# Layer 1 of a two-layer decoder: weight buffers, VectorE's order and norm matmuls rearranged

**Profile.** One profiled execution on the slowest core, in us unless ns is written; L12 is line 12 of the kernel. 1 busy time (PEld: TensorE's weight loads), 2 busy tenths in 40 slices (PEclk: granted clock), 3 DMA queues, 4 the chain that ended last, 5 costly groups with the idle time before them and its releaser, 6 DMA issues.

```text
span 1008.0 us, 15504 instructions; the slowest of 8 cores (1002.6 to 1008.0 us)
## 1 busy us (share of the span) xinstructions
PE 953.5 (95%) x6594; PEld 908.1 (90%) x6594; DVE 508.9 (50%) x795; ACT 416.6 (41%) x738; POOL 60.4 (6%) x77
## 2 busy tenths in 40 slices
PE   5969999999999999999999999999989998899996
PEld 4767778999899999999999999999767898899996
DVE  5386875438553321233333332539653306688865
ACT  5754454533432222222221122327245544667662
POOL 0000000210000000000000000110223213000001
PEclk9989999999999999999999999999899997899999
DMA  9931004420422222222222221245111222778773
GB/s 272 324 101 41 16 18 164 162 84 22 137 71 78 84 85 84 85 76 73 82 84 85 84 74 53 100 142 167 63 64 53 73 87 82 230 237 244 235 237 100
DMA packets 33575, 114.77 MB, mean 114 GB/s; under 512 B 3851, under 2 KB 5771, under 8 KB 33035
## 3 DMA queue, kind: packets, MB, share of 16 engines
q1 hardware_dynamic: 32211, 111.32, 34.5%
q10 hardware_dynamic: 1296, 2.47, 0.7%
HBM read 113.05 MB, written 0.72 MB: 113 GB/s over the span
## 4 chain that ended last, share of the span: by engine, by line
PE 83%; DVE 6%; ACT 4%; DMA 3%; SPq 2%; issue 1%; POOL 1%; POOLq 0%; DVEq 0%; ACTq 0%
PE PP L522 19%; PE PP L526 19%; PE PP L524 18%; PE PP L576 10%; PE PP L577 4%; PE PP L561 3%; DMA MT<-in_mem_tok 2%; PE PP L690 1%; SPq L1799 1%; PE PP L919 1%; PE PP L920 1%; PE PP L921 1%; PE PP L719 1%; DVE WL L1320 1%; PE PP L600 1%
## 5 line engine op out<-in xcount | busy, mean ns | idle before, releaser
L1320 DVE TENSOR_TENSOR WL<-WR,WH 128x1024 fp32r<-128x1024 f32 (+2 forms) x178 | 212.9, 1201 | 183.6 <-ACT WH L972 183.1
L972 ACT ACTIVATE WH<-WR 128x1024 fp32r<-128x1024 f32 (+2 forms) x178 | 179.5, 1014 | 67.6 <-DMA WR<-in_w 67.5
L522 PE MATMUL PP<-HH,WH 128*128 128x296 f32 (+1 forms) x880 | 200.8, 305 | 3.1 <-DVE GT L1623 2.4
L526 PE MATMUL PP<-HH,WL 128*128 128x296 f32 (+1 forms) x880 | 198.9, 303 | 0.0
L524 PE MATMUL PP<-HL,WH 128*128 128x296 f32 (+1 forms) x880 | 198.7, 303 | 0.0
L522 PEld LDWEIGHTS PP<-HH,WH 128*128 128x128 f32 x880 | 145.4, 190 | 5.5 <-DVE WL L1320 2.7
L524 PEld LDWEIGHTS PP<-HL,WH 128*128 128x128 f32 x880 | 145.8, 190 | 0.6
L526 PEld LDWEIGHTS PP<-HH,WL 128*128 128x128 f32 x880 | 145.1, 190 | 0.6
L576 PE MATMUL PP<-H,WH 128*128 128x352 f32 x352 | 102.5, 370 | 6.1 <-DVE WL L1320 3.5
L577 PE MATMUL PP<-H,WL 128*128 128x176 f32 x352 | 88.7, 252 | 0.0
L524 PE MATMUL PP<-IL,WH 128*128 128x296 f32 x352 | 76.7, 299 | 0.0
(11 more groups left out here) (194 smaller groups left out, 1391.7 us busy)
## 6 DMA issues: line engine op xcount, KB each, us to landing
WR<-in_w SPq DMA_DIRECT2D x172, 512.0 KB, 4.1
WR<-in_w SPq DMA_DIRECT2D x16, 384.0 KB, 3.5
XS<-in_x SPq DMA_DIRECT2D x8, 512.0 KB, 11.5
XT<-in_x_tok SPq DMA_DIRECT2D x8, 512.0 KB, 19.3
X<-in_slots ACTq DMA_DIRECT2D x8, 296.0 KB, 7.5
MR<-in_mem SPq DMA_DIRECT2D x2, 1024.0 KB, 13.7
WR<-in_w SPq DMA_DIRECT2D x6, 192.0 KB, 2.3
MT<-in_mem_tok SPq DMA_DIRECT2D x1, 1024.0 KB, 23.4
```

Of the source, the lines that this page charges most:

```text
L522: MM(o, wh, r, start=first, stop=False)
L526: ins = MM(o, wl, r, start=False, stop=last)
L972: return A(dst, src, ACT.Copy, scale=scale)
L1320: V.tensor_tensor(lo[:, 0:w], raw[:, 0:w], as_f32(hi[:, 0:w]), ALU.subtract).then_inc(w_lo_dve, 1)
```

**Timings so far.**

| what | value |
|---|---|
| time, median of 3 (lowest to highest) | 1011.08 us (1008.0 to 1024.39) |
| profiled execution, its own time | 1009.76 us |
| span of its slowest core | 1008.0 us |
| TensorE busy | 953.5 us, 95% |
| VectorE / ScalarE / GpSimd busy | 508.9 / 416.6 / 60.4 us |
| chain that ended last: TensorE, VectorE, ScalarE, DMA | 83%, 6%, 4%, 3% |
| memory values and queries of layer 1 | about 668 to 698 us |
| key products, memory attention, scores | about 698 to 818 us |
| output projection, FFN of layer 1 | about 818 to 1008 us |

**Reference program.**

```python
D_MODEL = 1024; SEQ = 1024; DEPTH = 2; N_MEM = 256; D_FF = 2816   # all f32
def rms_norm(x, g):
    return x * lax.rsqrt(jnp.mean(x * x, axis=-1, keepdims=True) + EPS) * g

for l in range(DEPTH):
    h = rms_norm(x, norm_gains[l, 0])
    z = h @ w_in[l]
    z_main, z_mem = z[..., :768], z[..., 768:]
    if l < 1:
        y_main = pool_mixer(z_main, w_pool[l], pool_scale[l])
    else:
        y_main = dilated_mixer(z_main, positions, shared)     # rope(q), 3 groups of windows, softmax
    y_mem = memory_attn(z_mem, mem, mem_norm[l], w_mem_kv[l]) # 4 heads over 256 memory slots
    y = jnp.concatenate([y_main, y_mem], axis=-1) @ w_out[l]
    x = x + rms_norm(y, norm_gains[l, 1])
    h = rms_norm(x, norm_gains[l, 2])
    gu = h @ w_gate_up[l]
    y = (jax.nn.silu(gu[..., :D_FF]) * gu[..., D_FF:]) @ w_down[l]
    x = x + rms_norm(y, norm_gains[l, 3])
    if l == 0:
        shared = build_shared_kv(x, positions, kv_norm, w_kv) # rope(k), v
return x
```

**Patch.** Four things are changed, all in layer 1.

1. From the seventh job of the output projection on, the ring has nine buffers. Three of them lie where the keys' input was, so they are free once the last value product is done. Weights of the FFN are split six jobs ahead (before: four), and some splits are placed by hand around the FFN's start. VectorE's low halves of the FFN's input follow two steps behind, before three.
2. In the key products VectorE takes the memory scores and the products with the sine first, the wide product with the cosine after them, and the weight splits of two key jobs later.
3. The addition that ends the rotation of the queries goes from GpSimd to VectorE.
4. On TensorE the norm rows go between the two halves of the last memory-value job, and the 18 + 18 norm columns of the key norm go between the matmuls of key tiles 6 and 7.

```diff
+NX = 3
+WIDE_FROM = J["out", 1, 6]
+WIDE_LOOK = 6
+_order = [NW + i for i in range(NX)] + [(WIDE_FROM + i) % NW for i in range(NW)]
+SLOT = [_j % NW if _j < WIDE_FROM else _order[(_j - WIDE_FROM) % (NW + NX)] for _j in range(NJ)]
+SLOT_FREE, LOADS = [], []
+_last, _n = {}, [0] * (NW + NX)
+for _j, _s in enumerate(SLOT):
+    SLOT_FREE.append(_last[_s] + 1 if _s in _last else (J["v", 1, (2, 1)] + 1 if _s >= NW else 0))
+    _last[_s] = _j
+    _n[_s] += 1
+    LOADS.append(_n[_s])
+def look(j):
+    if j in LAST:
+        return LOOK + 1
+    if J["out", 1, 1] <= j < J["out", 1, KT - 1] or JOBS[j].kind == "down" and JOBS[j].l == 1:
+        return WIDE_LOOK
+    return WIDE_LOOK - 1 if j == J["out", 1, KT - 1] else LOOK
...
+        o_wide = o_h + 8 * KT * NQ
+        WR += [at(f"WR{i}", [P, D], F32, o_wide + 8 * D * (i - NW)) for i in range(NW, NW + NX)]
...
-            def step(outs, wh, wl, rh, rl, first, last):
-                for o, r in zip(outs, rh):
-                    MM(o, wh, r, start=first, stop=False)
-                for o, r in zip(outs, rl):
-                    MM(o, wh, r, start=False, stop=False)
-                for o, r in zip(outs, rh):
-                    ins = MM(o, wl, r, start=False, stop=last)
+            def step(outs, wh, wl, rh, rl, first, last, between=None):
+                n = 0
+                for w, right in ((wh, rh), (wh, rl), (wl, rh)):
+                    for o, r in zip(outs, right):
+                        ins = MM(o, w, r, start=first and n < len(outs), stop=last and n >= 2 * len(outs))
+                        if between and n < 5:
+                            between(n)
+                        n += 1
...
-            memory_values(1, 1)
-            norm_rows(N_D0, ROWS, slots)
+            memory_values(1, 1, lambda: norm_rows(N_D0, ROWS, slots))
...
+            kv_chunks = slots + [(V_COL[a], a) for a in V_COLS]
+            def key_cols(part, n, i):
+                if n == i == 0:
+                    if part:
+                        pe.wait_ge(sq2, 2 * KT)
+                    else:
+                        pe.wait_ge(ss2, 2 * NADD)
+                first = 5 * n + (0, 2, 4)[i]
+                for at_ in range(first, min(first + (2, 2, 1)[i], len(kv_chunks))):
+                    c, a = kv_chunks[at_]
+                    end = at_ == len(kv_chunks) - 1
+                    ins = MM(cols_of(N_KV)[:, c:c + 1], (SS, SQ[1])[part][:, a:a + P], ONE,
+                             start=part == 0 and at_ == 0, stop=part == 1 and end)
+                    if part and end:
+                        ins.then_inc(cols_done, 1)
...
             for k in (KT - 2, KT - 1):
                 key_tile(k)
-                if k == KT - 1:
-                    norm_cols_of(N_KV, slots + [(V_COL[a], a) for a in V_COLS], SS, SQ[1], ss2, 2 * NADD, sq2, 2 * KT)
                 for n in range(2):
-                    key_job(n, (k,))
+                    key_job(n, (k,), None, lambda i: key_cols(k - (KT - 2), n, i))
...
                 if r == 2 and k in (2, 4):
-                    weights_hi(J[("gate", "up")[k // 4], 1, 2])
+                    weights_hi(J[("up", "gate")[k // 4], 1, (2, 3)[k // 4]])
...
                         stream(2, QS, 8 * 6, lambda k: H2[:, k, 0, :], sq1, ss1)
+                        weights_hi(J["gate", 1, 4])
                         root(N_X1, (0, 2))
...
-                    weights_hi(j + LOOK)
+                    weights_hi(j + WIDE_LOOK)
                     act.wait_ge(gate_scaled, o.i + 1)
                     A(g, g, ACT.Silu).then_inc(silued, 1)
-                    weights_hi(j + 1 + LOOK)
+                    weights_hi(j + 1 + WIDE_LOOK)
...
-                        if g_x is not None and k >= 3:
-                            dve.wait_ge(h_hi, KT * r + k - 2)
+                        if g_x is not None and k >= 2:
+                            dve.wait_ge(h_hi, KT * r + k - 1)
...
             def rope_queries():
-                V.tensor_tensor(QF[:, :, :], QRAW[:, 0:NMT, :], COS[:, QS].unsqueeze(1).to_broadcast([P, NMT, NQ]),
-                                ALU.mult).then_inc(q_scaled, 1)
                 dve.wait_ge(tables_scaled, 1)
                 for i, b in enumerate(Q_TURN):
                     dve.wait_ge(q_turned, i + 1)
                     V.tensor_tensor(QB[:, 2 * i:2 * i + 2, :], bank(b)[:, 0:2 * NQ].rearrange("p (t q) -> p t q", t=2),
                                     SIN[:, QS].unsqueeze(1).to_broadcast([P, 2, NQ]), ALU.mult).then_inc(q_part, 1)
+                V.tensor_tensor(QF[:, :, :], QRAW[:, 0:NMT, :], COS[:, QS].unsqueeze(1).to_broadcast([P, NMT, NQ]),
+                                ALU.mult).then_inc(q_scaled, 1)
+            def add_queries():
+                dve.wait_ge(q_scaled, 2)
+                dve.wait_ge(q_part, 3)
+                V.tensor_tensor(QF[:, :, :], QF[:, :, :], QB[:, :, :], ALU.add).then_inc(q_roped, 1)
...
-                if (o.kind, o.l) not in (("gate", 1), ("up", 1)):
-                    weights_lo(j + (LOOK + 1 if j in LAST else LOOK))
+                if (o.kind, o.l) not in (("gate", 1), ("up", 1)) and j not in KEYS_LATE:
+                    weights_lo(j + look(j))
...
+                    if n == 2:
+                        mem_score(1, 0)
+                        add_queries()
+                        weights_lo(j + LOOK)
+                        mem_probs(1, 0)
                     dve.wait_ge(raw_kept, n + 1)
...
                     if n == 1:
                         rope_queries()
+                        weights_lo(j + LOOK)
+                    if n == 3:
+                        mem_score(1, 1)
                     if n:
                         rope(n - 1)
+                    if n == 3:
+                        mem_probs(1, 1)
...
                     stream(2, N_Y1, Y1, QS, 8 * 5, 8 * 6)
-                    weights_lo(J["gate", 1, 2])
+                    weights_lo(J["gate", 1, 3])
                     invert(N_X1, (0, 2))
-                    weights_lo(J["up", 1, 2])
+                    weights_lo(J["gate", 1, 4])
...
-                    if n == 1:
-                        pool.wait_ge(q_scaled, 2)
-                        pool.wait_ge(q_part, 3)
-                        G.tensor_tensor(QF[:, :, :], QF[:, :, :], QB[:, :, :], ALU.add).then_inc(q_roped, 1)
...
             def load(j):
-                if j >= NW:
-                    sp.wait_ge(mm_done, j - NW + 1)
+                if SLOT_FREE[j]:
+                    sp.wait_ge(mm_done, SLOT_FREE[j])
                 w = width(j)
-                sp.dma_start(WR[j % NW][:, 0:w], w_all[j, :, 0:w]).then_inc(w_in[j % NW], 16)
+                sp.dma_start(WR[SLOT[j]][:, 0:w], w_all[j, :, 0:w]).then_inc(w_in[SLOT[j]], 16)
```

More of the change, by code:

```diff
@@ L326, in build @@
         H2 = at("H2", [P, KT, 2, NQ], F32R, o_h)
+        o_wide = o_h + 8 * KT * NQ
+        WR += [at(f"WR{i}", [P, D], F32, o_wide + 8 * D * (i - NW)) for i in range(NW, NW + NX)]
+        WL += [at(f"WL{i}", [P, D], F32R, o_wide + 8 * D * (i - NW)) for i in range(NW, NW + NX)]
+        WH += [at(f"WH{i}", [P, D], F32R, o_wide + 8 * D * (i - NW) + 4 * D) for i in range(NW, NW + NX)]
+        assert o_wide + 8 * D * NX <= o_h + 2 * KT * ROW
         o_m = take(8 * KT * MEM)
@@ L381, in cols_of @@
             return bank({N_X0: 1, N_KV: 5}.get(n, 7))[:, 480:512]
-        w_in = [sem(f"w_in{i}") for i in range(NW)]
+        w_in = [sem(f"w_in{i}") for i in range(NW + NX)]
         w_hi, w_lo_dve, w_lo_pool, mm_done = sem("w_hi"), sem("w_lo_dve"), sem("w_lo_pool"), sem("mm_done")
@@ L420, in wr @@
         def wr(j):
-            return WR[j % NW], WH[j % NW], WL[j % NW]
+            return WR[SLOT[j]], WH[SLOT[j]], WL[SLOT[j]]
         def in_ready(j):
-            return w_in[j % NW], 16 * (j // NW + 1)
+            return w_in[SLOT[j]], 16 * LOADS[j]
         def lo_ready(j):
@@ L613, in memory_keys, with memory_values @@
                     lambda k: pe.wait_ge(mem_lo, KT * l + k + 1))
-            def memory_values(l, c):
+            def memory_values(l, c, between=None):
                 j = J["memv", l, c]
@@ L626, in memory_values @@
                         ins = MM(o, h, wl[:, k, :], start=False, stop=(c == 1 and k == 3 and t == 0))
+                    if between and t:
+                        between()
                 ins.then_inc(mm_done, 1)
@@ L867, in key_rows, with key_job @@
                     norm_rows(N_KV, ROWS, slots)
-            def key_job(n, ks, ready=None):
+            kv_chunks = slots + [(V_COL[a], a) for a in V_COLS]
[13 more added lines that the diff above has]
+                        ins.then_inc(cols_done, 1)
+            def key_job(n, ks, ready=None, between=None):
                 j = J["k", 1, ROPE_ORDER[n]]
@@ L879, in key_job @@
                     ins = step([bank(JOBS[j].banks[0])[:, 0:w]], wh[:, k, :], wl[:, k, :], [HH[:, k, a:a + w]],
-                               [HL[:, k, a:a + w]], k == 0, k == KT - 1)
```

(20 more changed lines are left out.)

**Effect.** Faster: a run takes 1.1% less time than it did.

| | before | after |
|---|---|---|
| time, median | 1011.44 us | 999.08 us |
| lowest run | 1008.0 us | 997.55 us |
| profiled execution, span of the slowest core | 1008.0 us | 997.6 us |
| TensorE busy | 953.5 us | 949.4 us |

The ratio, taken without the longest execution of each kernel (1024.39 and 1057.48 us, which the medians include), is 0.9886, with a 95% interval of 0.9869 to 0.9904: 1.1% or 11.5 us faster. The 999.08 us lie within the forecast range and 2 us above the forecast of 997 us.

The account below looks back on a forecast made before the run. TensorE was taken to set the time, with gains only in seams: 5 + 1 + 1.2 + 1.8 + 3 = 12 us, from about 1010 to 998 us; 997 us was predicted, range 990.5 to 1004 us.

Parts of the forecast that it names:

- five more weights could be loaded and split: Layer 1's FFN start: nine buffers let five weights beyond the first four be ready, enough to cover TensorE's 3.5 us wait.
- The FFN term: Layer 1's FFN start: 5 us from covering TensorE's wait for weights, plus 1 us from ScalarE's last square and earlier input halves.
- a loss of 6.1 us: TensorE from 860 to 870 us: 29 matmuls at mean clock 0.67 where 74 would fit, 6.1 us lost.
- the work ahead of the FFN: Before layer 1's FFN: ScalarE's last square not behind a late weight, input low halves one step sooner; 1 us.
- Norm rows: Rows placed within the memory values: they come about 2 us sooner, shortening the 1.6 us before the queries; 1.2 us gained.
- Norm columns: 37 tiny matmuls, 4.22 us, moved among the key products; their weight loads remain, only partly hidden; 1.8 us gained.
- the low clock behind the block: After the 37 tiny norm matmuls: clock 0.80 over 7.08 us, a loss of some 1.4 us.
- VectorE's order: Key products: the memory scores' three products come first, removing a 2.2 us wait and shrinking later ones; 3 us, some swallowed behind.
- The way to a slower kernel: FFN: splits six jobs ahead hold ScalarE and VectorE, some 0.7 us in each of 22 steps, ending at 1014 us.

**Why the sum was right and three of its terms were not.**

The main cause of the 11.5 us is the start of layer 1's FFN. There TensorE had stood still for 3.48 us on every core, for one low half of weights, and gone on at half clock. The FFN part of the change alone (nine buffers, splits six jobs ahead and placed by hand, input halves one step sooner) took the kernel from 1010.89 to 1002.04 us (ratio 0.9919, 0.9902 to 0.9937), no hole was left, and the two stages from the last output matmul to the first down matmul fell from 111.8 to 103.3 us, by 8.5 us. That is most of the gain of the whole change; VectorE's new order gave most of the rest, 3 to 4 us.

**The hole needed both buffers and order.** The prediction took from the nine buffers that five more weights could be loaded and split. That was half of it. With nine buffers alone the hole stayed at 3.48 us on all eight cores, because ScalarE and VectorE still made the halves at their old places, behind the silu and the sums of the first pairs; no load stood in the chain up to the hole's end, neither there nor in the kernel before. With six buffers and an earlier split it shrank to 0.6 to 1.7 us, because load (4.21 us), high half (1.07 us) and low half (1.22 us) followed one another from the end of the first gate job. Only the two together brought 0. Even then two splits placed by hand mattered: with VectorE's two put back (along with its old order in the key products), a hole of 0.56 us returned; with that old order but the new splits there was none.

**The FFN term was too small: 6 us counted, 8.5 us measured.** The prediction read a loss of 6.1 us from one 10 us stretch, counted 5 us of it without saying why, and added 1 us for the work ahead of the FFN. From the first gate to the first down matmul 7.05 us were won. Of these the hole itself is 3.5 us, and the half clock behind it is worth 2.7 us by an estimate from the clock of each core (half of the time at half clock), in all 6.2 us, so the reading of 6.1 us was right and the 5 us were too few. Some 0.9 us more come from a shorter low-clock stretch at the FFN's start, which no term of the prediction held. The work ahead of the FFN became 1.4 us shorter, where 1 us had been counted. With nine buffers alone, on another chip, the stretch took 104.4 us, 5.5 us more than with the full FFN part; there the half clock behind the hole was worth 1.7 us on seven of the eight cores.

**Norm rows: 1.2 us counted, 0.2 us measured.** The prediction let the queries follow the rows at the old distance. That the rows come about 2 us sooner was right (1.4 to 2.1 us by core), and VectorE finished its first query tile that much sooner (6.3 to 6.9 us after the start of the norm columns, 8.3 before). The step that failed is the next one: ScalarE turns each tile into the matmul's input, and in its program two copies of the memory values stand ahead of the first tile. They wait for the last memory-value matmul, which the rows now push back. With the query tiles put ahead of these copies the first query matmul came 1.3 us sooner (7.41 us for 8.70), and 1.5 us sooner than in the kernel before (8.93). So the 1.2 us were of the right size for a change that moves both engines' work; the step that the prediction left out was ScalarE's own order. The Trainium skill, "TensorE: Matmul & The Clock Gate", section "Architectural detail: the array is 16× 32×32, not 1× 128×128", calls the queues of ScalarE and VectorE strict FIFO (first in, first out); by that rule an operation whose input is ready can't pass one whose input is not, and the trace agrees: the first tile was made right behind the copies, though VectorE had finished its input 1.2 to 1.9 us before.

**Norm columns: 1.8 us counted, 0.4 us lost.** The columns themselves became cheaper, from 4.0 to 3.3 us, but the key matmuls between which they stand went from 15.1 to 15.7 us. A key matmul right behind norm columns lasts 0.08 us longer than elsewhere (0.30 for 0.22 us with 480 columns, 0.24 for 0.16 us with 352), in ten places. The same page, section "Back-to-back issue gap", says that in a stream of weight loads and matmuls the spacing is set by both. That fits these numbers: the key matmul's weight load would then be hidden less well behind a one-column matmul. No run separates that from other causes. The prediction had also named the low clock behind the block, 1.4 us, as a loss. It was not won back: of the 18 cores that had the columns scattered and were not held near 0.81 of the clock, 17 still had a low-clock stretch there, and on 8 of the 18 it was the longer kind, with 20.8 us or more for the 19.5 us of the stage, against 2 of 20 with the columns in a block. The one core on which the clock held took 17.96 us.

**VectorE's order: 3 us counted, 3 to 4 us measured.** VectorE now takes first what the memory scores need. The wait ahead of the memory scores went as foreseen (5.08 to 2.88 us from the rotation of the queries to the scores), and the chain behind, which was expected to swallow some, gave 1.4 us more up to the first attention scores and 0.4 us after, 4.0 us in all. That mean includes low-clock stretches that some cores have and others don't. Against the kernel with the FFN part alone, which has the old order too, the difference is 3.1 us (98.8 to 95.6 us up to the output projection), and between the fastest cores 3.0 us (98.0 to 95.0 us). With the old order and the addition on GpSimd put back the stretch was 4.6 and 6.4 us longer on two cores, which confirms the sign; the addition's move alone was not tried. Part of the gain was turned into a new wait of 1.6 us for the rotated keys.

**The way to a slower kernel did not come up.** Splits queued six jobs ahead were to hold up ScalarE and VectorE in the FFN. They did not: TensorE ran 148 matmuls in 20 us before and after.

In sum 12 us were counted and 12.3 us measured over the stages (the forecast of 997 us is 1 us less than its own sum gave, 998 us). The agreement owes something to chance: by the means of the stages the FFN and VectorE's order were undersized by 3.5 us, the norm matmuls oversized by 3.2 us.

**What to carry to other kernels.**

A hole on the busiest engine is closed by everything that feeds it in turn: the free buffer, the load, and each conversion's place in its engine's program. Check all of them in the trace before crediting one; here either half of the remedy alone brought 1 to 2 us, hardly clear of the noise, and both brought 8.5.

When a result is made earlier, follow it through every engine up to the matmul that wants it, and look at what stands in front of it in each program. A wait of TensorE named after an engine doesn't tell whether that engine was late or only busy with something else.

Tiny matmuls put between large ones are not free: here each large one behind them took 0.08 us longer, and the clock still fell on 17 of 18 cores.

**What was not expected of the hardware.**

The low clock came without recorded idle time. In the block of 37 tiny matmuls before the change TensorE was busy for 4.22 of 4.22 us, and the mean clock was 0.80 in the 7 us behind it; scattered among key matmuls, they left it at 0.66 over 8 us in which TensorE was busy for 8.00. In the changed kernel the same stage cost 19.5 us on one core and 20.8 us on its neighbour with the same program, and with the same norm places in another run it cost 17.96 us on the only core whose clock held, so gains of about 1 us in such a stage have to be read over many cores.
